# Mixture-of-experts stage: experts in pairs of 64 slots from unsplit weights, with filler matmuls and another order of the softmax heads

**Trace summary.** One profiled execution on the slowest core, in us unless ns is written; L12 is line 12 of the kernel. 1 busy time (PEld: TensorE's weight loads), 2 busy tenths in 40 slices (PEclk: granted clock), 3 DMA queues, 4 the chain that ended last, 5 costly groups with the idle time before them and its releaser, 6 DMA issues.

```text
span 1320.5 us, 18739 instructions
## 1 busy us (share of the span) xinstructions
PE 1287.4 (97%) x7863; PEld 1128.7 (85%) x7863; DVE 992.7 (75%) x1124; ACT 738.6 (56%) x826; POOL 107.5 (8%) x99
## 2 busy tenths in 40 slices
PE   7999999999999999999999999999999999999996
PEld 7999888999998898799999698789778788888884
DVE  6979786877878836777855856766576889889896
ACT  6665884444442746354444464836433777676774
POOL 0001760200000000000000000024100000000000
PEclk9999999999999999999999999999998999999998
DMA  8544236577876542467765363330444889898992
GB/s 324 187 163 153 101 123 229 221 290 287 316 279 235 191 141 94 149 256 279 277 216 189 129 245 135 112 128 18 147 187 144 308 332 369 315 371 336 352 357 97
DMA packets 41625, 289.77 MB, mean 219 GB/s; under 512 B 4637, under 2 KB 5045, under 8 KB 7488
## 3 DMA queue, kind: packets, MB, share of 16 engines
q1 hardware_dynamic: 35712, 252.76, 51.3%
q0 software_dynamic: 5824, 35.74, 7.2%
HBM read 286.38 MB, written 2.11 MB: 218 GB/s over the span
## 4 chain that ended last, share of the span: by engine, by line
PE 88%; DVE 8%; ACT 2%; issue 1%; POOL 0%; DMA 0%; DVEq 0%; SPq 0%; ACTq 0%
PE banks L923 25%; PE banks L925 25%; PE banks L924 25%; PE banks L1492 2%; DVE w_lo L1729 2%; PE banks L1595 1%; DVE conv L1775 1%; DVE qkvT L2108 1%; PE banks L980 1%; PE banks L1096 1%; PE banks L1273 1%; PE banks L1104 1%; PE banks L1160 1%; PE banks L1627 1%; PE banks L1664 0%
## 5 line engine op out<-in xcount | busy, mean ns | idle before, releaser
L1729 DVE TENSOR_TENSOR w_lo<-raw,w_hi 128x2048 fp32r<-128x2048 f32 x237 | 542.8, 2297 | 102.7 <-ACT w_hi L404 101.0
L404 ACT ACTIVATE w_hi<-raw 128x2048 fp32r<-128x2048 f32 x237 | 449.8, 1909 | 16.9 <-DMA raw<-weights 16.7
L923 PE MATMUL banks<-hT_hi,w_hi 128*128 128x256 f32 x1120 | 319.9, 286 | 3.0 <-DVE w_lo L1760 3.0
L925 PE MATMUL banks<-hT_hi,w_lo 128*128 128x256 f32 x1120 | 318.4, 284 | 0.0
L924 PE MATMUL banks<-hT_lo,w_hi 128*128 128x256 f32 x1120 | 318.4, 284 | 0.0
L923 PEld LDWEIGHTS banks<-hT_hi,w_hi 128*128 128x128 f32 x1120 | 216.4, 193 | 6.2 <-issue 5.0
L924 PEld LDWEIGHTS banks<-hT_lo,w_hi 128*128 128x128 f32 x1120 | 216.3, 193 | 1.1
L925 PEld LDWEIGHTS banks<-hT_hi,w_lo 128*128 128x128 f32 x1120 | 216.3, 193 | 0.0
L923 PE MATMUL banks<-w_hi,act_hi 128*128 128x512 f32 x256 | 100.2, 391 | 0.4 <-DVE act_lo L1938 0.4
L924 PE MATMUL banks<-w_lo,act_hi 128*128 128x512 f32 x256 | 99.9, 390 | 0.0
L925 PE MATMUL banks<-w_hi,act_lo 128*128 128x512 f32 x256 | 99.6, 389 | 0.0
(11 more groups left out here) (433 smaller groups left out, 2036.6 us busy)
## 6 DMA issues: line engine op xcount, KB each, us to landing
raw<-weights SPq DMA_DIRECT2D x238, 1024.0 KB, 4.8
mod_raw<-weights POOLq DMA_DIRECT2D x24, 1024.0 KB, 5.2
ln_gain_bias<-ln_rows POOLq DMA_DIRECT2D x4, 1024.0 KB, 6.1
h<-x SPq DMA_DIRECT2D x2, 512.0 KB, 3.9
h<-x POOLq DMA_DIRECT2D x1, 1024.0 KB, 5.4
rms_gain<-rms_rows POOLq DMA_DIRECT2D x2, 512.0 KB, 6.0
h_rows<-h POOLq DMA_DIRECT2D x1, 1024.0 KB, 4.4
bias_rows<-bias_table POOLq DMA_DIRECT2D x1, 1024.0 KB, 10.4
```

The costliest lines, as they stand in the source:

```text
L404: A(hi[u % RING][:, :], raw[u % RING][:, :], ACT.Copy).then_inc(S["w_hi_done"], 1)
L923: mm(out, a[0], b[0], start=start, stop=False)
L925: return mm(out, a[1], b[0], start=False, stop=stop)
L1729: tt(lo[u % RING][:, :], raw[u % RING][:, :], hi[u % RING][:, :].bitcast(F32), ALU.subtract).then_inc(S["w_lo_done"], 1)
```

**Old kernel.**

| what | value |
| --- | --- |
| time, median of 3 runs | 1322.18 us |
| profiled execution: its time, its span | 1322.28 us, 1320.5 us |
| TensorE matmul busy, share of the span | 1287.4 us, 97% |
| weight load (overlaps) | 1128.7 us, 85% |
| VectorE busy | 992.7 us, 75% |
| ScalarE busy | 738.6 us, 56% |
| GpSimd busy | 107.5 us, 8% |
| DMA moved, mean rate | 289.77 MB, 219 GB/s |
| chain that ended last | TensorE 88%, VectorE 8%, ScalarE 2% |
| weight split: VectorE `w_lo`, ScalarE `w_hi` (237 units each) | 542.8 us, 449.8 us |

**Computes.**

```python
# t: 256 x 1024; 4 groups of 8 experts; D_FF_EXPERT = 256; TOPK_IN_GROUP = 2
pg = softmax(t @ w_rg + b_rg);            p_top, g_top = top_k(pg, 1)
le = (t @ w_re + b_re).reshape(T, 4, 8);  le_g = le of the token's group
v2, e2 = top_k(le_g, 2);                  w2 = softmax(v2) * p_top
comb[t, group, expert] = w2 at the two experts of the one group, 0 elsewhere
for gi in range(4):
    a = silu(t @ w_e_gate[gi]) * (t @ w_e_up[gi])      # 8 experts, 1024 -> 256
    y += sum over e of (a * comb[:, gi]) @ w_e_down[gi]  # 256 -> 1024
x = x + g2 * y;  out = rms_norm(x, final_norm_w)
```

**Change tried.** The order of the units becomes four gate-and-up units and two down units for each pair of experts. From the third unit of the expert stage on, a unit is loaded into one of twelve slots of 8 KB and used unsplit as fp32. Each expert has 64 slots (more tokens on one expert take the dense branch); one expert of a pair uses the rows 0 to 63 of the output, the other the rows 64 to 127. Every pair is scattered by itself into PSUM, where the sum over the 16 pairs accumulates. Gathering is a product of the split `normed` tokens with a 0/1 matrix of 8 experts x 64 slots. Seven matmuls on zeros are put ahead of the first transposes and eleven behind them; in softmax attention the exponential and the norm of a head come one head earlier; several semaphores are merged.

```diff
+SLOTS = 64
+CROWD = SLOTS
+RAW_RING = 12
+EXPERT_PAIRS = 16
+MOE_ORDER = []
+for _e in range(0, EXPERTS, 2):
+    MOE_ORDER += [gate_up_index(_e + _n, _half) for _n in range(2) for _half in range(2)]
+    MOE_ORDER += [down_index(_e), down_index(_e + 1)]
...
+RAW_FROM = gate_up_at(0, 1) + 1
+def raw_slot_kib(i):
+    return 16 * ((RAW_FROM + i // 2) % RING) + 8 * (i % 2)
...
@@ sync engine: loads
+                v = u - RAW_FROM
+                if v >= 0:
+                    sp.wait_ge(S["unit_done"], RAW_FROM + v // 2 - RING + 1 if v < RAW_RING else u - RAW_RING + 1)
+                    sp.dma_start(raw_m[v % RAW_RING][:, :], weights[FIRST[name] + n]).then_inc(moe_ready[v % RAW_RING], 16)
+                    continue
...
@@ scalar engine
             s_exp(0)
+            s_exp(1)
             conv2_first(0)
             for n in range(H_A):
-                if n < H_A - 1:
+                if 1 <= n < H_A - 1:
                     s_exp(n + 1)
...
+            def sparse():
+                for n in range(0, KD, 2):
+                    chunk(0, n, FIRST_CHUNK_BANKS[n % 4])
+                for p in range(EXPERT_PAIRS):
+                    g, j = divmod(p, 4)
+                    w = 128 if p == 0 else 256
+                    act.wait_ge(S["unit_done"], RAW_FROM + (2 if p == 0 else 6 * p + 2))
+                    A(sg[:, 0:w], PS[:, 0, 0:w], ACT.Silu).then_inc(S["g_silu"], 1)
+                    act.wait_ge(S["st_mm"], p + 1)
+                    A(unread_sum[:, :], PS[:, 1, T:2 * T], ACT.Copy, accum_out=slot_w[:, p:p + 1]
+                      ).then_inc(S["pair_act"], 1)
+                    if g < 3:
+                        chunk(g + 1, 2 * j, DOWN_BANKS[0])
+                    act.wait_ge(S["e_tr"], p + 1)
...
+                        last = A(eT[:, :, :], PS[:, 1, 0:T].rearrange("p (c s) -> p c s", c=2), ACT.Copy)
+                    last.then_inc(S["pair_act"], 1)
+                    for c in range(2):
+                        s = slice(512 * c, 512 * c + 512)
+                        act.wait_ge(S["yg_sb"], 2 * p + c + 1)
+                        wait(act, S["sc_mm"], p)
+                        A(yh[:, s], ysum[:, s], ACT.Copy).then_inc(S["yg_hi"], 1)
...
@@ tensor engine
+                warm_up(11, 0)          # at the end of to_T
...
+            def warm_up(n, b):
+                for _ in range(n):
+                    mm(PS[:, b, :], warm[:, 0:P], warm[:, P:P + 512], start=True, stop=True)
+            pe.wait_ge(S["scan_init"], 1)
+            warm_up(7, 0)
             to_T(0, h, (("x_in0", 32), ("x_in1", 16)))
...
+            def chunk(g, n, bank):
+                for t in range(TT):
+                    for i, part in enumerate((hnh, hnl)):
+                        last = mm(PS[:, bank, :], part[:, t, n * P:(n + 1) * P],
+                                  choose[g % 2][:, t, :, :].rearrange("p e s -> p (e s)"),
+                                  start=t == 0 and i == 0, stop=t == 1 and i == 1)
+                last.then_inc(S["ch_mm"], 1)
...
+                def gate_up(p):
+                    g, j = divmod(p, 4)
+                    x = hgT[g % 2]
+                    for half in range(2):
...
+                            own = [(128 * j + 64 * n, [raw_unit(6 * p - 2 + 2 * n + half, 4)[:, k, :] for k in range(4)])
+                                   for n in range(2)]
+                        for k in range(4):
+                            kk = 4 * half + k
+                            for n, (c, w) in enumerate(own):
+                                o = PS[64 * n:64 * n + 64, 0, 0:256 if p == 0 else 512]
+                                last = mm(o, x[:, kk, c:c + 64], w[k], start=kk == 0, stop=kk == 7)
+                        last.then_inc(S["unit_done"], 3 if p and half else 1)
...
+                def down(p):
+                    pe.wait_ge(S["pair_act"], 2 * p + 2)
+                    wait(pe, S["yg_sb"], 2 * p)
...
+                    w = [raw_unit(6 * p + 2 + n, 2) for n in range(2)]
+                    for c in range(2):
+                        for k in range(2):
+                            for n in range(2):
+                                o = PS[64 * n:64 * n + 64, DOWN_BANKS[c], :]
+                                last = mm(o, eT[:, k, 64 * n:64 * n + 64], w[n][:, k, 512 * c:512 * c + 512],
+                                          start=k == 0, stop=k == 1)
+                        last.then_inc(*((S["half_down"], 1) if c == 0 else (S["unit_done"], 2)))
+                def scattered(p):
+                    for c in range(2):
+                        pe.wait_ge(S["yg_lo"], 2 * p + c + 1)
+                        for t in range(TT):
+                            for i, part in enumerate((yh, yl)):
+                                last = mm(PS[:, OUT_Y[t][c], :], spread[p % 2][:, t * P:(t + 1) * P],
+                                          part[:, 512 * c:512 * c + 512], start=p == 0 and i == 0,
+                                          stop=p == EXPERT_PAIRS - 1 and i == 1)
...
+                for p in range(EXPERT_PAIRS):
...
+                    gate_up(p)
+                    spread_T(p)
+                    if g < 3:
+                        wait(pe, S["yg_sb"], 2 * p)
+                        pe.wait_ge(S["select"], 2 * g + 3)
+                        for n in range(2):
+                            chunk(g + 1, 2 * j + n, DOWN_BANKS[n])
+                    gated_T(p)
+                    if p:
+                        scattered(p - 1)
+                    down(p)
+                scattered(EXPERT_PAIRS - 1)
...
@@ vector engine
+                for p in range(EXPERT_PAIRS):
...
+                    dve.wait_ge(S["g_silu"], 2 + p + 1)
+                    tt(ge[:, 0:w], PS[:, 0, w:2 * w], sg[:, 0:w], ALU.mult).then_inc(S["gu_done"], 1)
+                    dve.wait_ge(S["pair_act"], 2 * p + 1)
+                    wait(dve, S["sc_mm"], p - 1)
+                    ts(spread[p % 2][:, :], PS[:, 1, T:2 * T], 0.0, None, ALU.is_gt).then_inc(S["s_ready"], 1)
+                    if g < 3:
+                        chunk(g + 1, 2 * j + 1, DOWN_BANKS[1])
+                    if j == 3 and g < 3:
+                        weigh_slots(g + 1)
+                        if g < 2:
+                            choose_slots(g + 2)
+                    for c, s in halves():
+                        dve.wait_ge(*((S["half_down"], p + 1) if c == 0 else (S["unit_done"], RAW_FROM + 6 * p + 4)))
+                        stt(ysum[:, s], PS[:, DOWN_BANKS[c], :], slot_w[:, p:p + 1], mod[:, 5, s], ALU.mult, ALU.mult
+                            ).then_inc(S["yg_sb"], 1)
+                    for c, s in halves():
+                        dve.wait_ge(S["yg_hi"], 2 * p + c + 1)
+                        tt(yl[:, s], ysum[:, s], yh[:, s].bitcast(F32), ALU.subtract).then_inc(S["yg_lo"], 1)
```

More of the change, by code:

```diff
@@ L70, with gate_up_index, down_index @@
 TABLE_W = 384
[L71 to L78, removed]
+SLOTS = 64
+CROWD = SLOTS
+RAW_RING = 12
+EXPERT_PAIRS = 16
+def gate_up_index(e, half):
+    g, n = divmod(e, 8)
+    return 24 * g + (half if n == 0 else 3 * n - 1 + half)
+def down_index(e):
+    g, n = divmod(e, 8)
+    return 24 * g + (3 * n + 4 if n < 7 else 23)
+MOE_ORDER = []
+for _e in range(0, EXPERTS, 2):
+    MOE_ORDER += [gate_up_index(_e + _n, _half) for _n in range(2) for _half in range(2)]
+    MOE_ORDER += [down_index(_e), down_index(_e + 1)]
 COUNT = dict(COUNTS)
@@ L102, in gate_up_at, with gated_by @@
 def gate_up_at(e, half):
[L104 to L105 removed]
+    return at("moe", gate_up_index(e, half))
 def down_at(e):
[L109 to L115, removed]
+    return at("moe", down_index(e))
+RAW_FROM = gate_up_at(0, 1) + 1
+OLD_UNITS = [len(range(j, RAW_FROM, RING)) for j in range(RING)]
+def raw_slot_kib(i):
+    return 16 * ((RAW_FROM + i // 2) % RING) + 8 * (i % 2)
+def gated_by(e):
+    return 2 + TT * e if e >= 0 else 0
 CONV_HALVES = (1, 1, 2, 1, 1, 2, 1, 1)
@@ L357, in build, with unit_ready @@
         raw_ready = [S[f"raw_ready{j}"] for j in range(RING)]
+        moe_ready = [S[f"moe_ready{j}"] for j in range(RING)] + [raw_ready[(RAW_FROM + j) % RING] for j in range(RING)]
+        def unit_ready(v):
+            i = v % RAW_RING
+            old = OLD_UNITS[(RAW_FROM + i) % RING] if i >= RING else 0
+            return moe_ready[i], 16 * (old + v // RAW_RING + 1)
         def bank(n, m=1):
@@ new lines, in every, with split_m @@
+            def every():
+                def split_m(u):
+                    v = u - RAW_FROM
+                    act.wait_ge(*unit_ready(v))
+                    act.wait_ge(S["unit_done"], u - 1)
+                    A(hi_m[v % 2][:, :], raw_m[v % RAW_RING][:, :], ACT.Copy).then_inc(S["w_hi_done"], 1)
+                act.wait_ge(S["rt_done"], 2)
+                act.wait_ge(S["ch_mm"], 4)
+                for e in range(EXPERTS):
+                    if e:
+                        for half in range(2):
+                            split_m(gate_up_at(e, half))
```

(200 more changed lines are left out.)

376 lines of the change are left out of this document (152 added, 224 removed).

**Predicted.** The prediction took the expert stage's loads as the limit: 264 us from near 1003 us, ending near 1267 us, plus 16 us for the last down products, scatter and final norm, gave 1284 us, range 1266 to 1308 us.

**Effect.** The kernel now needs 4.7% less time.

The changed kernel takes 1260.28 us (median of 4 runs, 1259.87 to 1261.75) against 1322.27 us of the kernel before on the same chip: a ratio of 0.9533, 95% interval 0.9518 to 0.9548, 62 us less. The profiled execution took 1259.87 us with a span of 1258.0 us.

What follows compares the result with a forecast made beforehand.

Steps and rivals of the forecast that it cites:

- The overlap: Expert stage: two halves of TensorE's array overlap, so a pair's products cost 10.3 us; without overlap a pair costs 24.8 us.
- TensorE's cost of a pair: Expert stage: 10.3 us of products plus some 4 us of gathering, transposes and scattering, about 14.5 us, 15.5 with gaps.
- the loads become the limit: Expert stage: 94 units of 1.05 MB at 373 GB/s take 264 us, 16.9 us a pair.
- The 373 GB/s: Load rate shown when the DMA engines are 0.95 busy, used for the 94 units of the expert stage.
- the twelve buffers: Expert stage: the change gives the loads twelve buffers where there were six.
- The start of the loads: Before the experts: loads can start near 1003 us, when the first slots of the old ring come free.
- the loads stand close behind: Expert stage: loads at 16.9 us a pair against TensorE's about 14.5 us, or 15.5 with gaps.
- A microsecond or two at most: Filler matmuls and reordered softmax heads: together they bring a microsecond or two at most.

Runs made afterwards that it cites:

- the halves in turn: Changed kernel with all steps of one expert of a pair run before the other's, so neighbouring matmuls use the same array half: 1289.86 us (one run).

**Why the prediction was right in direction and too cautious in size.**

The main cause of the measured 62 us: two experts' unsplit fp32 products run at the same time in the two halves of TensorE's array, so a pair's products take 10.4 us where 72 split products took 16.3 us, and TensorE, which set the pace of the expert stage before and after, needs 54.7 us less for it (229.6 us instead of 284.3). With gate and up of both experts put on one half, as many matmuls of the same width in the same order, the kernel took 1365.5 us, 105 us more, and a pair's 32 records of gate and up (the trace has two for each fp32 matmul) took 13.9 us instead of 7.04. The other 7.9 us lie ahead of the experts.

- The overlap was forecast from attention, where four records 64 columns wide took 0.66 us and two at full width 0.70 us. Right. The Trainium skill ("TensorEngine Tiling (Array Packing)", Key Properties) says that different tiles can run their matmuls in parallel; these traces agree.
- TensorE's cost of a pair was forecast as 14.5 us, or 15.5 with gaps. It measured 14.74 us with gathering and 14.1 us without.
- The step that failed is "the loads become the limit", at 373 GB/s and 16.9 us a pair. That term was mis-sized: the loads moved 421 GB/s, 14.9 us a pair, at which 94 units are 234 us of transfer and not 264 us, and TensorE never waited for weights. The 373 GB/s came from the kernel before with its DMA engines 0.95 busy and was taken as the most that the loads can move. But there TensorE's release of ring slots held the loads: from 1010 to 1310 us SyncE waited for TensorE before all of its 90 issues, 265.6 us in total. The prediction named the twelve buffers and gave them no effect on the rate. The rate follows the depth of the ring: with the ring cut to six slots, and the split still gone, the stage moved 362 GB/s, TensorE waited 25.6 us for weights and the kernel took 1296.1 us.
- The start of the loads was mis-sized, too. The sum let them begin near 1003 us; the kernel before had issued the first of these 94 units at 983.1 us, and the changed kernel issued it at 975.5 us and eight by 985.2 us, because every freed slot of 16 KB takes two units. Its last load landed near 1228 us and not near 1267. An estimate from these rows: 15.8 MB had been moved by 1030 us, and the other 82.8 MB at 373 GB/s would have ended near 1252 us. Of the 39 us by which the loads ended earlier than forecast, the start so carries some 15 and the rate some 24.
- That the loads stand close behind was right: with half of gate and up's steps left out TensorE had 54 us less to do, but the kernel took 1248.3 us, only 12 us less, with 29.6 us of waits for weights and the same 421 GB/s.
- "A microsecond or two at most" for the filler matmuls and the softmax heads was the second mis-sized term. Attention begins 1.9 us earlier and its last product with the values 7.6 us earlier, the experts 7.9 us earlier, and with both parts put back alone the kernel took 1268.4 us, 8.1 us more. The prediction gave no sum for this term; three waits for `prob` in attention, 3.6 us, had lain on TensorE's chain, and the granted clock was 0.83 in the ten microseconds from 805 us, behind the longest of them, where it is 1.00 now.

Where the 24 us between 1284 and 1260 lie, by the spans: the sum put the last load near 1267 us and with it the last product near 1270 us; the last product ended at 1244.5 us. 7.9 us of that is the experts' earlier start; the rest is that the stage ran at TensorE's 14.7 us a pair, and not at the loads' 16.9 from 1003 us on.

**What to carry to other kernels.**

A transfer rate read while another engine paces the loads is a lower bound, even at a high DMA busy share; take the ceiling from a stretch where the consumer waits although many loads are queued (with six slots TensorE waited as well, and the loads moved only 362 GB/s). Narrow matmuls are worth pairing when they fall on different halves of the array, and whether they overlap can be read from how many records fit into a stretch. What a saving costs elsewhere belongs in the sum: here the gathering and scattering of every pair took back 42 of the 97 us that the products saved. When two limits come within a few per cent of each other, removing work from one buys little: here 54 us of TensorE's work bought 12.

**What the runs showed of the hardware that was not expected.**

**A busy DMA share near 1 is not the highest rate.** With the halves in turn, where a pair's 16.61 us of TensorE paced the loads, the window reads:

```profile
1060.00:1200.00 140.00, 140.00 (x576) 64.75 (x574) 41.51 (x67) 25.94 (x58) 0.00 (x0) 1.00 0.98 380
```

0.98 busy at 380 GB/s, and 1.01 busy at 421 GB/s in the changed kernel; with the ring of six, where TensorE waited for weights, 0.94 busy at 362 GB/s. The Trainium skill ("DMA: Bandwidth & Descriptors", Where 436 GB/s comes from) says that about 358 GB/s of the memory side binds loads; 420 GB/s was measured here over the 160 us from 1040 to 1200 us, so the measurement decides. The table of the Trainium skill ("DMA: Bandwidth & Descriptors", Measured (HBM→SBUF, 128 partitions, SWDGE, issued from GpSimd)) gives 341 GB/s for a 1 MB transfer and 425 GB/s for 16 MB, measured on GpSimd's path; queued 1 MB loads from SyncE come near the second.

**The halves overlap across several instructions.** Two matmuls in a row on one half cost nothing (3.5 us for down either way); four in a row took gate and up from 6.96 to 8.85 us, 1.9 us more, because the first four and the last four of its 32 records ran alone, 0.43 us each.

**The first products of the kernel start further apart without the filler matmuls.** The kernel before, then the changed one, which has run eighteen filler matmuls:

```profile
11.74 0.41 PE L924 MATMUL banks<-hT_lo,w_hi 128*128 128x256 f32 x1
11.96 0.41 PE L925 MATMUL banks<-hT_hi,w_lo 128*128 128x256 f32 x1
...
16.29 0.28 PE L925 MATMUL banks<-hT_hi,w_lo 128*128 128x256 f32 x1
16.40 0.28 PE L923 MATMUL banks<-hT_hi,w_hi 128*128 128x256 f32 x1
```

```profile
11.80 0.28 PE L991 MATMUL banks<-hT_lo,w_hi 128*128 128x256 f32 x1
11.91 0.28 PE L992 MATMUL banks<-hT_hi,w_lo 128*128 128x256 f32 x1
```

Before, the same products start every 0.21 us until about 16 us and every 0.12 us from then on; with the fillers they start every 0.12 us at once. The changed kernel's first product starts 0.2 us later and yet it is 1.9 us ahead at 110 us. With the fillers and the new order of the heads taken out of the changed kernel, the products start every 0.21 us again, until 17.3 us. The spacing of 0.21 us is that of the products behind the wait for `prob`, where the granted clock was 0.83; but here the profile's granted clock reads 1.00 for the first 20 us of all three, so the rows don't name the cause.
